# DeltaNet scan: the six pieces of the block inverses in two places of a step pair instead of four

**Profile.** The page is one execution under the profiler, slowest core; times in us unless marked ns, Lnnn a source line. Parts: engine busy times, 40 slices in busy tenths (PEclk is TensorE's granted clock), DMA queues, the critical chain, the costliest instruction groups (busy, mean ns, idle before and its releaser), DMA issues. The chain is left out here.

```text
span 2290.4 us, 39296 instructions
## 1 busy us (share of the span) xinstructions
PE 2067.2 (90%) x16511; PEld 1252.3 (55%) x16511; DVE 981.1 (43%) x1710; ACT 626.1 (27%) x1293; POOL 275.7 (12%) x351
## 2 busy tenths in 40 slices
PE   4997999999998788787899999999999599989993
PEld 3556576765555477676555555555455544434441
DVE  2246666652786477575451000110232423323334
ACT  6223766662443333331320000000111111101112
POOL 2000100000000145452000000000000012212220
PEclk8999999999999989998999999999999599999996
DMA  9424100001000234443212111111432756687846
GB/s 337 154 74 139 34 5 1 1 2 62 22 24 5 42 50 71 70 73 57 66 54 47 28 28 28 28 28 46 158 106 78 243 159 186 174 264 204 230 83 211
DMA packets 256381, 210.16 MB, mean 92 GB/s; under 512 B 147468, under 2 KB 219472, under 8 KB 255568
## 3 DMA queue, kind: packets, MB, share of 16 engines
q1 hardware_dynamic: 244912, 168.73, 25.1%
q0 software_dynamic: 11296, 38.92, 7.5%
HBM read 160.20 MB, written 47.25 MB: 91 GB/s over the span
## 5 line engine op out<-in xcount | busy, mean ns | idle before, releaser
L825 PE MATMUL ps<-R 128*128 128x512 f32 (+1 forms) x816 | 300.9, 528 | 3.9 <-DVE R L1559 1.8
L1111 PE MATMUL ps<-R 128*128 128x512 f32 (+1 forms) x768 | 281.2, 525 | 4.4 <-POOLq L2240 2.3
L1195 PE MATMUL ps<-R 128*128 x560 | 251.7, 604 | 15.2 <-SPq L712 13.0
L825 PEld LDWEIGHTS ps<-R 128*128 128x128 f32 x816 | 157.7, 194 | 142.1 <-issue 131.9
L1111 PEld LDWEIGHTS ps<-R 128*128 128x128 f32 x768 | 146.8, 192 | 136.3 <-issue 126.2
L1195 PEld LDWEIGHTS ps<-R 128*128 128x128 f32 x560 | 108.1, 194 | 153.2 <-issue 153.2
L1895 DVE TENSOR_TENSOR R<-ps,R 128x512 f32<-128x512 f32 (+1 forms) x48 | 28.9, 602 | 377.7 <-ACT R L1459 376.9
L1625 DVE TENSOR_SCALAR_CACHE_REDUCE R<-ps 128x512 f32<-128x512 f32 (+1 forms) x208 | 128.3, 666 | 57.2 <-PE ps L921 57.0
L1136 PE MATMUL ps<-R 128*128 128x512 f32 x320 | 142.1, 603 | 3.8 <-PEq L1123 3.8
L2250 POOL DMA_INDIRECT R<-h_scratch,slot_i x35 | 34.3, 981 | 914.0 <-DVE slot_i L2055 719.2
L1116 PE MATMUL ps<-R 128*128 128x512 f32 (+1 forms) x384 | 141.4, 522 | 0.0
(11 more groups left out here) (303 smaller groups left out, 2802.0 us busy)
## 6 DMA issues: line engine op xcount, KB each, us to landing
R<-in_w_mod_dram SPq DMA_DIRECT2D x12, 2048.0 KB, 9.0
R<-in_w_gate_e_dram SPq DMA_DIRECT2D x16, 1024.0 KB, 5.7
R<-in_w_up_e_dram SPq DMA_DIRECT2D x16, 1024.0 KB, 10.8
R<-in_w_down_e_dram SPq DMA_DIRECT2D x16, 1024.0 KB, 13.2
R<-in_w_in_dram SPq DMA_DIRECT2D x30, 512.0 KB, 5.5
R<-tu_scratch SPq DMA_DIRECT2D x80, 128.0 KB, 3.4
R<-in_x_sample_dram SPq DMA_DIRECT2D x16, 512.0 KB, 6.2
token_sums<-R SPq DMA_DIRECT2D x10, 512.0 KB, 5.2
```

The costliest lines, as they stand in the source:

```text
L825: last = mm(ps[:, u % 4, 0:w], w_sb[n % NW][:, k, :], hT[:, k, c0:c0 + w], start=(k == 0), stop=(k == KD - 1))
L1111: mm(ps[:, o + x, 0:w], wk[:, x, k, :], hT[:, k, c0:c0 + w], start=(k == 0), stop=(k == KD - 1))
L1195: last = mm(ps[:, 2 + t % 2, :], hsT[t % 2][:, k, :], R[:, bass.ds(at + (RB + k * 512), 512)], start=(k == 0), stop=(k == KD - 1))
```

**Timings so far.**

| what | value |
|---|---|
| median of 3 runs | 2288.82 us (2288.43 to 2291.75) |
| the profiled execution's own time | 2292.17 us |
| its span in the profile | 2290.4 us |
| busy in the span: PE, PEld, DVE, ACT, POOL | 90%, 55%, 43%, 27%, 12% |
| mean granted TensorE clock | 0.955 |
| x4 masking (L1823), first and last start of its 20 | 806.9 and 1092.2 us |

**Task.**

```python
def gated_delta_chunked(q, k, v, beta, g, s0):
    ...
    lmat = jnp.where(strict, jnp.einsum('bhnik,bhnjk->bhnij', k_beta, k) * decay, 0.0)
    tmat = lax.linalg.triangular_solve(eye + lmat, jnp.broadcast_to(eye, lmat.shape),
                                       left_side=True, lower=True, unit_diagonal=True)
    u = jnp.einsum('bhnij,bhnjv->bhniv', tmat, v_beta)
    w = jnp.einsum('bhnij,bhnjk->bhnik', tmat, k_beta * jnp.exp(g)[..., None])
    ...
    def step(S, xs):
        q_c, k_c, u_c, w_c, a_c, gl_c = xs
        v_new = u_c - jnp.einsum('bhck,bhkv->bhcv', w_c, S)
        o_c = jnp.einsum('bhck,bhkv->bhcv', q_c, S) + jnp.einsum('bhij,bhjv->bhiv', a_c, v_new)
        S = S * jnp.exp(gl_c)[..., None, None] + jnp.einsum('bhck,bhcv->bhkv', k_c, v_new)
        return S, o_c
```

**Patch.** For the pairs b = 2 to 9, pieces 0 and 1 go to place 2 of the odd step 2b - 3, and pieces 2, 3, 4 and 5 to place 0 of the even step 2b - 2. Before, piece 1 stood at place 0, piece 2 at place 1 and pieces 3, 4 and 5 at place 2 of the step 2b - 2. The first pair (b = 1) stays, and so do the instructions themselves.

```diff
         BASE_AT = {(0, 0): [(1, 0)], (0, 1): [(1, 1), (1, 2)], (0, 2): [(1, 3), (1, 4), (1, 5)]}
         for b in range(2, NCK // 2):
-            BASE_AT |= {(2 * b - 3, 2): [(b, 0)], (2 * b - 2, 0): [(b, 1)], (2 * b - 2, 1): [(b, 2)], (2 * b - 2, 2): [(b, 3), (b, 4), (b, 5)]}
+            BASE_AT |= {(2 * b - 3, 2): [(b, 0), (b, 1)], (2 * b - 2, 0): [(b, 2), (b, 3), (b, 4), (b, 5)]}
```

**Effect.** The kernel now needs 0.91% more time.

The changed kernel took 2311.40 us (median of 4 runs, 2310.31 to 2315.50) beside 2288.62 us for the kernel before; the ratio is 1.0091, with a 95% interval of 1.0070 to 1.0111. A second series of the same kernel, run later, gave 2312.16 us beside 2284.48 us, ratio 1.0120 (1.0097 to 1.0142). It is slower by about 1%, some 21 to 28 us. Its profiled execution took 2315.50 us, with a span of 2313.6 us.

The account below looks back on a forecast made before the run. The prediction took the scan to be bound by the chain of TensorE and VectorE handing results to each other, not by the busier engine. (3.0 + 0.5 - 1.3) = 2.2 us per pair, times eight, is 17 us: 2306 us, range 2288 to 2322.

Parts of the forecast that it names:

- The even step ends 3 us later, and 0.5 us more by the clock: Scan's even steps: pieces 2 to 5 delay state addition and u5, 3.0 us; TensorE idles, then runs slower, perhaps 0.5 us.
- The odd step gains 1.3 us: Scan's odd steps: pieces 3 to 5 no longer hold back the x4 masking, about 1.3 us less per pair.
- The transfer's wait almost vanishes, because the inverses leave some 3.4 us earlier: TensorE's wait for the inverses' transfer, 20.7 us over eight pairs, almost vanishes; inverses leave some 3.4 us earlier.
- Eight pairs make 17 us: Whole scan: a net loss of 2.2 us per pair, times eight pairs, lengthens the kernel by 17 us.
- 2306 us: Whole kernel: the forecast time, range 2288 to 2322 us; chance of slower by over 0.2% 0.70.
- The other side, 2269 us, if both old waits fell away and the block cost little: Scan: VectorE's block costs only 10 us, transfer and masking waits, 30.0 us, vanish; chance of faster by over 0.2% 0.20.
- TensorE's granted clock: Scan's even steps: a rival tested in the experiments, that half of the loss is the clock falling behind the new waits.

**Why the prediction was right.**

The main cause of the loss, 21 to 28 us, is the order of VectorE's program. Pieces 2 to 5, 6.1 us of work in the mean, now stand as one block in the even step, between its x4 masking and its last result, u5, and TensorE waits for what VectorE does behind them, the state addition (L1846) first. The eight even steps grew from 128.2 to 157.1 us (16.0 to 19.6 us each), and within them the stretch from the masking to the state addition from 3.7 to 6.7 us. With piece 1 moved alone the kernel took the time of before, ratio 1.0007 (0.9991 to 1.0024); with the four pieces behind the state addition, but still ahead of u5, the loss stayed at 1.0104 (1.0073 to 1.0135); with two of the four pieces put behind the step it was gone again, 1.0015 (0.9993 to 1.0037).

- *The even step ends 3 us later, and 0.5 us more by the clock.* Right in size, 3.6 us per even step (28.9 / 8), but partly by luck. The prediction laid out one step. In it the state addition was to come 14.5 us behind the start of the odd step's u5, and the even step's u5 to start 4.0 us behind that, or 4.5 us with the clock. Measured were 14.0 and 5.6 us in the mean of the eight steps (14.7 us to the state addition in the step shown, 965.51 to 980.25): the way from the state addition to u5 was put 1.1 us too short. The state addition that came sooner made up for a part of it, and the step of before that was taken for comparison for the rest: it was 15.5 us long, where the mean is 16.0 us. (The prediction's 3.5 us behind 1003 also make 1006.5, not 1006.3.) Its 4 us of idle TensorE were 3.8 us per wait (26.3 us in 7).
- *The odd step gains 1.3 us.* Right in kind. Its state addition came 5.77 us behind the even step's u5 in place of 7.04 us, 1.3 us sooner, as no pieces stand ahead of its masking any more. Of this the steps kept 0.8 us (5.9 / 7), and 1.2 us in a second trace of the changed kernel.
- *The transfer's wait almost vanishes, because the inverses leave some 3.4 us earlier.* Right: the store of the inverses went out 2.5 us behind the end of the even step's u5 (986.25 to 988.78) in place of 5.9 us (973.57 to 979.44 in the trace of before), and TensorE's wait for the transfer fell from 20.7 to 4.3 us (6.1 us in the second trace).
- *Eight pairs make 17 us.* The profiled scan took 18.1 us longer, but partly by luck: the even and odd steps together added 23.0 us (28.9 - 5.9), and the three steps behind the last piece gave back 4.9 us, which the sum left out, as step 18 no longer waited for its transfer (15.8 to 11.1 us).
- *2306 us.* The measured 2311.4 us lies in the range. Some of the missing 5 us may lie in the trace that the sum was taken from: one even step there took 20.7 us against 13.7 to 16.9 us for the other seven, and that execution was 3.4 us above the median of its kernel. The kernel with piece 1 moved alone, which takes the same time, had a scan of 270.9 us in its trace, beside 280.0 us. Runs of the kernel before spread from 2278.7 to 2300.2 us, so the rest can't be divided further.
- *The other side, 2269 us, if both old waits fell away and the block cost little.* The waits for the transfer and the masking did fall, by 20.4 us of 30.0, but the new one for the state addition is 26.3 us.

TensorE's granted clock isn't a rival but a follower of the wait, and its share of the loss isn't settled. With some 2 us of the wait filled by repeated products the clock over the scan rose from 0.89 to 0.96 and the profiled scan shrank by 8 us (298.1 to 290.1), most of it behind the state addition, where the clock had been 0.64 in the step shown. But two traces of kernels with the same time differ by 9 us, and the ratio to the kernel before was 1.0088 (1.0059 to 1.0116) against 1.0091 and 1.0120 without the filling. So no share of the loss is shown to be the clock's alone.

The Trainium skill, in "Perfetto Trace Analysis", section "Optimization Strategies", advises to optimize the engines that block the critical path while TensorE is idle and waits for them. This trace agrees, and here the blocking work was work that nobody awaited at that place: the result of pieces 2 to 5 left for DRAM only 8.6 us after it was done (980.21 to 988.78).

**What to carry to other kernels.**

When side work goes into the program of an engine that is not the busiest (before, VectorE was busy for 70% of the steps 2 to 16), ask at each place what the next instruction of that engine releases: here a block of 6.1 us ahead of a state addition cost 3.6 us per even step, although the engine had idle time elsewhere. In this kernel small portions in the gaps of the dependent chain beat one block. Finishing early helps only as far as the result also leaves earlier: here the inverses waited 8.6 us for the sync queue, which first had to send the triangles. A wait that disappears from the list of waits is a gain only if no new one of the same size is in the list.

**What the runs showed of the hardware that was not expected.**

- TensorE's granted clock was 0.64 over the 4.6 us behind a wait of 2.4 us. A clock below 1 in a stretch means that part of it ran at 1.2 in place of 2.4 GHz. The 32 corner products of L1049 took 0.88 us there, and 0.60 us at the odd step behind it. The Trainium skill, in "TensorE: Matmul & The Clock Gate", Part 1, states that the clock depends on how busy the engine has lately been. This trace agrees.
- Filling a wait with matmuls was not free here: with 224 added products per even step TensorE stood 49.0 us in pauses for which the profile names no other engine (18.6 us without them), and the kernel was 7.6 us slower than the changed kernel beside it, at a clock of 0.98. What causes these pauses is not shown.
- The expert stage, which has the same instructions in all kernels, took 410.5 us in the trace of the kernel before, and 418.1 and 410.7 us in two traces of the changed kernel. A difference of spans from one pair of traces must be located before it is explained.
